# An eleventh weight buffer in the expert stage, and the small transfers moved from GpSimd to SyncE

## What was changed

BUFFERS goes from 10 to 11. The room for the new 16 KB per partition comes from the scratch memory of GpSimd's transfers, which is set to 1 KB, and from the list constants, which now share the memory of hid_turned. GpSimd then issues no transfer any more: the parameters of the hybrid layers are issued by ScalarE at the start, and the context, the mixer's small inputs and those of the router by SyncE, between its weight loads. The eleventh unit is issued right behind the tenth.

```diff
--- before.py
+++ after.py
@@ -985,6 +985,11 @@
             src = g[name][bass.ds(l, 1), row:row + D, col:col + UNIT]
         sp.dma_start(g["ring"][:, n % RING], src.rearrange("o (k p) n -> p (o k) n", p=P)).then_inc(
             g["landed"][n % RING].sem, g["landed"][n % RING].one())
+        if l == DEPTH - 1 and kind == "unit" and u == Z_UNITS + 5:
+            sp.dma_start(g["next"]["stack"][:, :, 0:T], g["next"]["ctxT"]).then_inc(
+                g["next"]["ctx_in"].sem, g["next"]["ctx_in"].one())
+        if l == DEPTH - 1 and kind == "unit" and u == Z_UNITS + 9:
+            mixer_small_loads(sp, nc, g["next"])
         if l == 0 and n == 1:
             sp.dma_start(g["cons"][:, :], g["cons_dram"][:, SHARED_CONST:CONST_WIDTH]).then_inc(
                 g["cons_in"].sem, g["cons_in"].one())
@@ -1158,8 +1163,11 @@
 IN_DONE = (4, 8, 10, 14, 18, 22, 26, 30)
 
 
-def mixer_loads(sp, nc, g):
+def mixer_loads(sp, nc, g, moe):
     for n, u in enumerate(IN_ORDER):
+        if n == RING:
+            sp.wait_ge(g["y_out"].sem, g["y_out"].at(None, DEPTH * Y_PAIRS))
+            moe_early_loads(sp, nc, moe)
         if n >= RING:
             sp.wait_ge(g["p_done"].sem, g["p_done"].at(None, IN_DONE[n - RING]))
         else:
@@ -1199,29 +1207,28 @@
     return base + (i * C2 if d == 0 else (STEPS - 1) * C2 - i * C2)
 
 
-def mixer_pool(pool, nc, g, moe):
-
-    pool.wait_ge(g["y_done"].sem, g["y_done"].at(DEPTH - 1, 5))
-    pool.dma_start(g["stack"][:, :, 0:T], g["ctxT"]).then_inc(g["ctx_in"].sem, g["ctx_in"].one())
+def mixer_small_loads(sp, nc, g):
+
+    def load(dst, src):
+        sp.dma_start(dst, src).then_inc(g["mix_in"].sem, g["mix_in"].one())
+
+    load(g["mcons"][:, :], g["mcons_dram"])
+    load(g["w2d"][:, :], g["w2_decay"][0].rearrange("d r c -> (d r) c"))
+    load(g["a2i"][:, :], g["a2_iclr"][0].rearrange("d r c -> (d r) c"))
+    load(g["g2g"][:, :, :], g["g2_gate"][0].rearrange("d r c -> r d c"))
+    sp.wait_ge(g["wf_zero"].sem, g["wf_zero"].at(None, 1))
+    for side in range(2):
+        lo, hi = side * 64, side * 64 + 64
+        load(g["wf"][lo:hi, :, lo:hi], g["w_fno"][0, side::2].rearrange("g c e -> c g e"))
+
+
+def mixer_pool(pool, nc, g):
+
     pool.wait_ge(g["y_done"].sem, g["y_done"].at(DEPTH - 1, 9))
     nc.gpsimd.memset(g["wf"][:, :, :], 0.0).then_inc(g["wf_zero"].sem, g["wf_zero"].one())
-    pool.wait_ge(g["wf_zero"].sem, 1)
-    pool.dma_start(g["mcons"][:, :], g["mcons_dram"]).then_inc(g["mix_in"].sem, g["mix_in"].one())
-    pool.dma_start(g["w2d"][:, :], g["w2_decay"][0].rearrange("d r c -> (d r) c")).then_inc(
-        g["mix_in"].sem, g["mix_in"].one())
-    pool.dma_start(g["a2i"][:, :], g["a2_iclr"][0].rearrange("d r c -> (d r) c")).then_inc(
-        g["mix_in"].sem, g["mix_in"].one())
-    pool.dma_start(g["g2g"][:, :, :], g["g2_gate"][0].rearrange("d r c -> r d c")).then_inc(
-        g["mix_in"].sem, g["mix_in"].one())
-    for side in range(2):
-        lo, hi = side * 64, side * 64 + 64
-        pool.dma_start(g["wf"][lo:hi, :, lo:hi], g["w_fno"][0, side::2].rearrange("g c e -> c g e")).then_inc(
-            g["mix_in"].sem, g["mix_in"].one())
     pool.wait_ge(g["y_out"].sem, g["y_out"].at(None, DEPTH * Y_PAIRS))
     nc.gpsimd.memset(g["lat_pad"][:, :, :, :], 0.0)
     nc.gpsimd.memset(g["ctx_pad"][:, :, :], 0.0).then_inc(g["wf_zero"].sem, g["wf_zero"].one())
-
-    moe_early_loads(pool, nc, moe)
 
     def cuts(turn):
         for k in range(LEVELS):
@@ -2341,7 +2348,7 @@
     PLACES.append(2 if _t in (AGAIN - 1, AGAIN) else
                   3 + sum(k == WIDE for k in KINDS[2:_t]) - 2 * (_t > AGAIN) if KINDS[_t] == WIDE else
                   16 + KINDS[:_t].count(NARROW))
-BUFFERS = 10
+BUFFERS = 11
 LOADED = [t for t in range(PASSES) if t != AGAIN]
 USED_BY = [AGAIN if t == AGAIN - 1 else t for t in LOADED]
 BEFORE_LOOP = E_UNITS * LOADED.index(LAST)
@@ -2456,8 +2463,7 @@
     sb("few", [TC, 4])
     sb("gap", [8])
     extra = sb("extra", [4, DC * UNIT])
-    sb("lists", [LIST_WIDTH])
-    sb("hid_turned", [4 * P])
+    g["lists"] = sb("hid_turned", [4 * P])
     choice = sb("choice", [4, TC, N_EXPERTS])
     for i, name in enumerate(("logit", "above", "equal", "count")):
         g[name] = choice[:, i]
@@ -2476,10 +2482,12 @@
     sb("sel", [TC, SLOTS])
     sb("h_sel", [4 * P])
     sb("spot", [3])
+    last = sb("last_buffer", [DC * UNIT])
 
     first = [g["ring"][:, i].rearrange("p a b -> p (a b)") for i in range(RING)]
     more = [more[:, i].rearrange("p a b -> p (a b)") for i in range(3)]
-    g["buffers"] = [first[1], more[1], extra[:, 2], extra[:, 1], more[2], extra[:, 3], first[2], first[0], more[0], extra[:, 0]]
+    g["buffers"] = [first[1], more[1], extra[:, 2], extra[:, 1], more[2], extra[:, 3], first[2], first[0], more[0], extra[:, 0],
+                    last[:, :]]
     g["h3"] = shared[:, :].rearrange("p (c t) -> p c t", c=DC)
     for i, name in enumerate(("lin", "sig", "hid", "glu")):
         g[name] = shared[:, i * 4 * P:(i + 1) * 4 * P]
@@ -2526,7 +2534,7 @@
     sp.wait_ge(g["mo_done"].sem, g["mo_done"].at(None, 2))
     early(6)
     sp.wait_ge(g["mo_done"].sem, g["mo_done"].at(None, 4))
-    sp.dma_start(g["lists"][:, :], g["lists_dram"]).then_inc(g["late_in"].sem, g["late_in"].one())
+    sp.dma_start(g["lists"][:, 0:LIST_WIDTH], g["lists_dram"]).then_inc(g["late_in"].sem, g["late_in"].one())
     for name, width in (("b2", D // GROUPS), ("b1", 2 * D_FF // GROUPS)):
         for q in range(GROUPS):
             sp.dma_start(g[name][q * N_EXPERTS:(q + 1) * N_EXPERTS, :],
@@ -2535,6 +2543,7 @@
     early(8)
     sp.wait_ge(g["x_part"].sem, g["x_part"].at(None, DC))
     early(9)
+    early(10)
 
     for n in range(BUFFERS, BEFORE_LOOP):
         old = n - BUFFERS
@@ -2557,12 +2566,12 @@
             load(BEFORE_LOOP + j, e)
 
 
-def moe_early_loads(pool, nc, g):
+def moe_early_loads(sp, nc, g):
 
     a = MOE_CONST["b_router"][0]
     for dst, src in ((g["moec"][:, 0:a], g["moe_const_dram"]), (g["moec"][:, a:], g["moe_par_dram"]),
                      (g["wr"][:, :, :], g["w_router"][0].rearrange("(k p) e -> p k e", p=P))):
-        pool.dma_start(dst, src).then_inc(g["moe_in"].sem, g["moe_in"].one())
+        sp.dma_start(dst, src).then_inc(g["moe_in"].sem, g["moe_in"].one())
 
 
 def moe_pool(pool, nc, g):
@@ -3184,7 +3193,7 @@
             sp.dma_start(shared["mpar"][:, :], shared["mpar_dram"]).then_inc(start_in.sem, start_in.one())
             for l in each_turn(hyb, DEPTH, layer_names):
                 hybrid_loads(sp, nc, hyb, l)
-            mixer_loads(sp, nc, mix)
+            mixer_loads(sp, nc, mix, moe)
             moe_loads(sp, nc, moe, mix)
 
             for i in range(4):
@@ -3194,16 +3203,16 @@
 
         @block.gpsimd
         def _(pool):
-            pool.dma_start(hyb["par"][:, :, :], shared["par_dram"].rearrange("l p n -> p l n")).then_inc(
-                hyb["par_in"].sem, hyb["par_in"].one())
             for l in each_turn(hyb, DEPTH, layer_names):
                 hybrid_pool(pool, nc, hyb, l)
-            mixer_pool(pool, nc, mix, moe)
+            mixer_pool(pool, nc, mix)
             moe_pool(pool, nc, moe)
 
         @block.scalar
         def _(act):
 
+            act.dma_start(hyb["par"][:, :, :], shared["par_dram"].rearrange("l p n -> p l n")).then_inc(
+                hyb["par_in"].sem, hyb["par_in"].one())
             act.wait_ge(eps_set.sem, 1)
 
             act.wait_ge(start_in.sem, start_in.at(None, 3))
@@ -3244,7 +3253,7 @@
     import concourse.bacc as _bacc
     from concourse.bass_utils import run_bass_kernel_spmd as _run
 
-    nc = _bacc.Bacc("TRN2", target_bir_lowering=False, num_devices=1)
+    nc = _bacc.Bacc("TRN2", target_bir_lowering=False, num_devices=1, dynamic_dma_scratch_size=1024)
     i = {k: np.asarray(v) for k, v in inputs.items()}
 
     def down(a):
```

## What the kernel has to compute

```python
def moe_ffn(h, w_router, b_router, w1, b1, w2, b2):
    logits = h.astype(f32) @ w_router.astype(f32) + b_router.astype(f32)
    top_val, top_idx = lax.top_k(logits, TOP_K)
    gates = jax.nn.softmax(top_val, axis=-1)
    ...
    def expert_block(args):
        tok_b, e = args
        xb = h[tok_b]
        u = xb @ w1[e] + b1[e]
        glu = jnp.minimum(u[:, 0::2], SWIGLU_LIMIT)
        lin = jnp.clip(u[:, 1::2], -SWIGLU_LIMIT, SWIGLU_LIMIT)
        act = glu * jax.nn.sigmoid(SWIGLU_ALPHA * glu) * (lin + 1.0)
        return act @ w2[e] + b2[e]

    y = lax.map(expert_block, (slot_tok.reshape(n_blocks, EXPERT_BLOCK), block_e))
    out = jnp.zeros((n_tok, h.shape[1]), f32).at[slot_tok].add(slot_gate[:, None] * y.reshape(n_slots, -1))
    return out.astype(h.dtype)
```

## Where the time went without the edit

| what | before |
|---|---|
| time, median of 3 (lowest to highest) | 2622.72 us (2619.81 to 2623.28) |
| the profiled execution: time, span | 2620.26 us, 2618.4 us |
| TensorE (PE) busy, share of the span | 2374.9 us, 91% |
| DVE, ACT, POOL busy | 896.0, 519.8, 149.7 us |
| transfers issued by SyncE (q1) | 616.84 MB |
| transfers issued by GpSimd (q0) | 4.37 MB |
| units loaded for the experts, us from issue to landing | 116 + 76, 42.9 and 44.2 |
| chain that ended last | PE 74%, DMA 20% |

### Profiler output for the unedited kernel

One profiled execution on the slowest core, in us unless ns is written; L12 is line 12 of the kernel. 1 busy time (PEld: TensorE's weight loads), 2 busy tenths in 40 slices (PEclk: granted clock), 3 DMA queues, 4 the chain that ended last, 5 costly groups with the idle time before them and its releaser, 6 DMA issues.

```text
span 2618.4 us, 42590 instructions
## 1 busy us (share of the span) xinstructions
PE 2374.9 (91%) x18872; PEld 1604.2 (61%) x18872; DVE 896.0 (34%) x1953; ACT 519.8 (20%) x1121; POOL 149.7 (6%) x124
## 2 busy tenths in 40 slices
PE   8999999999999999999998788899778799788776
PEld 6866887888885787888887677533223233222222
DVE  1863363311295346332466664411001111010002
ACT  2100232400101113230234534211001111010001
POOL 0050000000013000000002231000000000000000
PEclk9999999999999999999999999999999999999998
DMA  7546232334545422335430002999999999999996
GB/s 256 211 163 220 99 120 105 129 113 171 196 164 209 177 97 97 129 129 190 162 129 3 4 4 81 371 413 427 428 427 427 427 428 427 427 427 427 428 428 263
DMA packets 134503, 623.93 MB, mean 238 GB/s; under 512 B 5120, under 2 KB 5648, under 8 KB 109360
## 3 DMA queue, kind: packets, MB, share of 16 engines
q1 hardware_dynamic: 133328, 616.84, 59.3%
q0 software_dynamic: 992, 4.37, 0.5%
HBM read 620.14 MB, written 1.05 MB: 237 GB/s over the span
## 4 chain that ended last, share of the span: by engine, by line
PE 74%; DMA 20%; ACT 2%; DVE 2%; issue 1%; SPq 0%; ACTq 0%; DVEq 0%
PE bank L268 26%; DMA extra<-in_w 12%; DMA ring<-in_w 8%; PE bank L459 6%; PE bank L1405 4%; PE bank L481 4%; PE bank L289 4%; PE bank L1356 4%; PE bank L2758 4%; PE bank L2810 3%; PE bank L2766 2%; PE bank L2816 1%; PE bank L1664 1%; PE bank L357 1%; PE bank L2708 1%
## 5 line engine op out<-in xcount | busy, mean ns | idle before, releaser
L268 PE MATMUL bank<-hT,ring 128*128 128x256 f32 x3136 | 690.6, 380 | 2.4 <-DVE hT L719 2.4
L268 PEld LDWEIGHTS bank<-hT,ring 128*128 128x128 f32 x3136 | 593.4, 190 | 94.9 <-issue 13.6
L754 DVE SCALAR_TENSOR_TENSOR a_buf<-v_pad,par,a_buf 128x256 f32<-128x256 f32 x480 | 215.8, 533 | 0.0
L2758 PE MATMUL bank<-ring,h_sel 128*64 128x512 f32 x640 | 146.6, 603 | 28.2 <-DMA ring<-in_w 28.2
L1405 PE MATMUL bank<-ring 64*64 64x64 f32 (+1 forms) x5696 | 133.8, 229 | 24.9 <-issue 8.8
L1405 PEld LDWEIGHTS bank<-ring 64*64 64x64 f32 x5696 | 121.4, 137 | 39.9 <-issue 11.9
L3067 DVE TENSOR_SCALAR early_late<-bank 128x256 f32<-128x256 f32 x34 | 14.4, 424 | 378.8 <-PE bank L2758 377.1
L3080 DVE TENSOR_SCALAR early_late<-bank 128x256 f32<-128x256 f32 x16 | 6.8, 425 | 370.5 <-PE bank L2766 370.5
L2766 PE MATMUL bank<-ring,h_sel 128*32 128x512 f32 x624 | 90.1, 693 | 46.3 <-DMA ring<-in_w 46.2
L2758 PEld LDWEIGHTS bank<-ring,h_sel 128*64 128x64 f32 x640 | 45.0, 138 | 128.1 <-issue 92.3
L2758 PE MATMUL bank<-extra,h_sel 128*64 128x512 f32 x448 | 101.1, 596 | 20.9 <-DMA extra<-in_w 20.9
(11 more groups left out here) (478 smaller groups left out, 2721.1 us busy)
## 6 DMA issues: line engine op xcount, KB each, us to landing
ring<-in_w SPq DMA_DIRECT2D x116, 2048.0 KB, 42.9
extra<-in_w SPq DMA_DIRECT2D x76, 2048.0 KB, 44.2
ring<-in_w_in SPq DMA_DIRECT2D x66, 2048.0 KB, 7.9
ring<-in_w_ada SPq DMA_DIRECT2D x12, 2048.0 KB, 7.8
ring<-in_w_ret_out SPq DMA_DIRECT2D x8, 2048.0 KB, 7.9
ring<-in_w_out SPq DMA_DIRECT2D x6, 2048.0 KB, 8.5
ring<-in_w_conv_out SPq DMA_DIRECT2D x4, 2048.0 KB, 8.5
ring<-in_w_attn_out SPq DMA_DIRECT2D x4, 2048.0 KB, 7.9
```

Source lines behind the costliest of these rows:

```text
L268: mm = nc.tensor.matmul(out[:, j, :], w[:, k, col + j * P:col + (j + 1) * P], rhs[:, k, :], start=(k == 0), stop=(k == DC - 1))
L754: ins = nc.vector.scalar_tensor_tensor(out=y[:, c, :], in0=v[:, c, t:t + T], scalar=w, in1=y[:, c, :], op0=ALU.mult, op1=ALU.add)
L2758: mm = nc.tensor.matmul(half(flat[4 + b], side), rows[:, c, j // 2, :], w[:, at:at + UNIT], start=False, stop=final)
```

## On the chip

The kernel needs nearly the same time, 0.27% less.

| | before | after |
|---|---|---|
| median of 10 runs (lowest to highest) | 2621.2 us (2618.97 to 2624.61) | 2614.49 us (2612.53 to 2617.64) |
| ratio, 95% interval | | 0.9973 (0.9964 to 0.9981) |
| the profiled execution: time, span | 2620.26 us, 2618.4 us | 2612.53 us, 2610.7 us |

The change saved 6.7 us of the medians, and the interval puts the gain between 5.0 and 9.4 us (0.0019 and 0.0036 of 2621.2). The median of before is 1.5 us lower than that of the three runs which the prediction started from. The profiled execution of after is also the fastest of its ten, so its span shows more than the usual gain.

What follows compares the result with a forecast made beforehand. The prediction took expert-weight transfer, with full DMA engines, to bound the kernel from about 1690 to 2600 us. Its sum was 2622.7 - 5.0 = 2617.7, with a part given back 2618 us, range 2614.5 to 2622.5.

Steps and rivals of the forecast that it cites:

- The expert stage is limited by the weight transfers, at 5.0 us a load: From about 1690 to 2600 us, full DMA engines at 422 GB/s set the pace; a 2,048 KB load takes about 5.0 us.
- The idle stretch ahead of the first release takes the whole load: Between the tenth load's end, about 1686.3 us, and bytes after the 1691.31 release, the eleventh load fits into 6.7 us.
- The load that waits for the expert list can go at about 1698.4 us: List written at 1697.12 us plus an estimated 1 us to read it; the load was issued at 1701.66 us before.
- The small transfers and the scratch are worth zero: Small transfers moved to SyncE ahead of stages paced by TensorE, and the shorter scratch: both counted as zero.
- The feared rival: Mixer: 2.7 MB of small loads push the projection weights back by 6.4 us, giving 2629 us; chance of slower 0.06.
- the base: The whole kernel's time before the change, from which the sum starts: 2622.7 us.
- the gain of the eleventh load: Expert stage: every load from the 1713.86 us release on is one place ahead, worth 5.0 us at the end.
- a part given back: Later starts in the expert stage may return some of the 5.0 us, moving the forecast from 2617.7 to 2618 us.
- The queue holds through once the list-bound load goes at 1698.4 us: Expert stage: the queue then lasts to the release at 1713.86 us, where the engines fell to 164 GB/s before.
- In the steady state an eleventh buffer changes nothing: With the DMA engines full in the expert stage, the extra buffer only saves idle DMA time ahead of it.
- within 0.2%: The whole kernel's time counts as unchanged by the 0.2% bound; chance 0.54, against 0.40 for faster.
- The forecast's fallback: Expert stage: if the list-bound load stayed at 1701.66 us, only about 2.5 us of gain would be left.

## Looking back

### Why the forecast of no change, at 2618 us, was wrong, and what in it was right

The main cause of the measured gain is the eleventh load ahead. Without it the DMA engines stand idle for some 6.7 us, from the end of the tenth load until TensorE has released the first buffer and the bytes of the next load flow. With it they move a load of 2 MB in that time. The expert stage is limited by these engines to its end, so most of the load's 5 us comes off the end. With ten buffers and every other part of the change kept, the kernel took 2623.6 us; with eleven, on the same chip, 2618.76 us; before, 2623.21 us. That is 4.8 us for the eleventh buffer. With eleven buffers of which the extra one was held back until load 20, so that the idle time stayed, it was 2621.76 us: the lead ahead of the first release carries the gain, not the depth.

What held, point by point:

- *The expert stage is limited by the weight transfers, at 5.0 us a load.* The rate is 427 to 428 GB/s over 760 us, so a load takes 4.9 us; the forecast's 422 GB/s came from a window that runs into the tail, where the loads end. That depth brings nothing here held nearly: with the lead only from load 20 on, loads took 48.1 us to land where ten buffers take 43 to 44, and the time was the same as before within the measurement. The Trainium skill bears on this rate: "DMA: Bandwidth & Descriptors", section "Where 436 GB/s comes from", derives 435.2 GB/s for the ports into the on-chip memory, and also says that the HBM side, at about 358 GB/s for a core, binds transfers from HBM. The trace comes within 2% of the first figure and contradicts the second as a limit for this kernel, which runs on one core: its loads come from HBM at 427 to 428 GB/s. At 358 GB/s, by that page's figure, a load would take an estimated 5.9 us.
- *The idle stretch ahead of the first release takes the whole load.* From 1684 to 1688 us 242 GB/s were moved before and 430 after. With ten buffers and the rest of the change, the rate fell again, to 270 GB/s and then to 0 in the 4 us up to just behind the first release.
- *The load that waits for the expert list can go at about 1698.4 us.* It went at 1696.01 us in a trace that was 2.39 us ahead at the first release, which is 1698.40.
- *The small transfers and the scratch are worth zero.* With them alone (ten buffers) the ratio was 1.0003 (0.9994 to 1.0012). The Trainium skill, on the same page, says in its section "Issuing engines are not separate DMA queues" that the engine which starts a transfer saves only sequencer time, as all run on the same 16 engines; this ratio agrees. The feared rival, the mixer's loads pushed back by 2.7 MB of small ones for 6.4 us, did not come: the five traces with the moved transfers issue loads 7 and 8 of the experts, which come behind the mixer's, at 1661.2 to 1666.7 us, 1664.3 on the mean, and before it was 1663.8; and 6.4 us lie far outside the interval of the kernel with ten buffers.

What failed was the sum. Its first wrong term is the base. It started at 2622.7 us, the median of three runs; ten runs put before at 2621.2 us, and these 1.5 us went straight into the forecast time. Its second is the gain of the eleventh load, 5.0 us less 0.3 for "a part given back". Loads 7 and 8 (counted from 0, so two of those issued ahead) are the last before the kernels differ in depth; from their issue to the end the two traces differ by 5.1 us, so 5.0 was right as a net figure and 0.3 us too much was taken off it.

That the net figure was right is in part luck, as two steps behind it missed and cancelled each other:

- *The queue holds through once the list-bound load goes at 1698.4 us.* It did not. The twelfth load, issued at the first release, gives the engines 4.9 us of work, but the next one, which waits for the list, went 7.09 us behind the release and its bytes flow later still. The forecast had counted such a delay, 1.7 us, at the first release and left it out here. In the 8 us around this hole the engines idled 2.0 us, against 1.1 before. The hole at 1712 to 1716 us did not close either (254 GB/s before, 324 after). In the first 136 us behind the issue of loads 7 and 8 the gain was 4.1 us, so 0.9 of the 5.0 was missing. How this splits was not settled: the first release also came 0.3 us later behind that issue than with ten buffers (27.76 against 27.48 us).
- *In the steady state an eleventh buffer changes nothing.* In the 724 us behind these 136 the rate went from 427 to 428 GB/s, and the lead in moved bytes grew from 4.1 to 4.9 us. With the extra buffer held back until load 20 the rate was 428 as well. Why one more load in the queue moves a little more was not found.

The base and the 0.3 us are together 1.8 of the 3.5 us between 2618 and 2614.49 us. The other 1.7 us, by which the first comparison (6.7 us) is above 5.0, no part of the change was found to carry: the same two kernels compared again gave 4.5 us, and two executions of the same changed code differ by 5.5 us ahead of the expert stage. That it is scatter between executions is the reading that fits; what lies behind all of that scatter was only followed to stretches in which TensorE was granted 1.2 GHz, and it stays open.

The call of "within 0.2%" was a close one that the mechanism could not settle: 5.0 us is 0.19% of the time, and the two comparisons measured 0.27% and 0.18%. The range was drawn as if the base were known to better than its three runs allow: its lower end, 2614.5 us, lies a hundredth of a microsecond above the median. The forecast's fallback, that only 2.5 us would be left if the list-bound load stayed at 1701.66 us, has no working, and no run tested it.

### What to carry to other kernels

A buffer more in a stage that is limited by transfers is worth mainly the idle transfer time ahead of the first release, and there at most one transfer's length (here 4.1 of 4.9 us arrived, and depth added some 0.8 us over the next 724 us). Look for a window with 0 GB/s between the last load ahead and the first release, not at the waits of TensorE in the steady state. Then follow the next few loads one by one, as another wait (here the expert list) can give the lead back. And where two traces are compared for a few microseconds, cut both at the last event that the change can't touch: here the pieces behind it agree within 0.7 us for two executions of the same kernel (949.5 and 950.2 us) and within 0.9 us for the three kernels without the early lead, while those ahead of it scatter by 5.5 us.

### What the runs showed of the hardware

In these kernels the issue of a load holds SyncE for longer, the more loads are under way. With nine buffers no single issue of a weight load between 1740 and 2575 us took over 0.35 us; with ten some 25 took over 1 us, up to 2.8; with eleven over 90 did, and some 70 of those over 3 us. Most of these took 3.5 or 4.1 us, a little less than the 4.9 us that one load takes to move, and the longest took 8.5. Two issues on SyncE's timeline of after:

```profile
1947.84 4.10 SPq L2514 DMA_DIRECT2D extra<-in_w  x1
```

```profile
2302.87 4.09 SPq L2514 DMA_DIRECT2D ring<-in_w  x1
```

and two of before, at about the same place:

```profile
2305.75 0.33 SPq L2504 DMA_DIRECT2D ring<-in_w  x1
2308.73 0.33 SPq L2506 DMA_DIRECT2D extra<-in_w  x1
```

In the table of issues, 48.1 us to landing at 4.9 us a load is about ten loads under way. No cost of it shows here: the DMA engines are full meanwhile, and in this stage SyncE issues nothing but these loads; a kernel that issues small, urgent transfers on the same engine would wait behind it (not tried).
